# Joint Strassen chunks of a SwiGLU FFN: the shared product copied into PSUM by ScalarE instead of added twice by VectorE

### What does this kernel compute?

```python
def _ffn_half(x, g, w_gu, w_down):
    h = _rmsnorm(x, g)
    gate, up = jnp.split(h @ w_gu, 2, axis=-1)
    return (jax.nn.silu(gate) * up) @ w_down
...
for i in range(DEPTH):
    x = x + 0.5 * _ffn_half(x, norm_g[i, 0], ffn_w_gate_up[i, 0], ffn_w_down[i, 0])
    h = _rmsnorm(x, norm_g[i, 1])
    ...
    x = x + m.astype(x.dtype)
    x = x + 0.5 * _ffn_half(x, norm_g[i, 2], ffn_w_gate_up[i, 1], ffn_w_down[i, 1])
```

### Which lines change?

VectorE's sum of P1 with bank B is made another way. ScalarE copies P1 from bank A into bank B before P6 begins (SEED), and P6 no longer starts its bank afresh: it accumulates on the copy, and so do P7 and P4 behind it. ScalarE copies bank B to SBUF after P6 (U2) and again after P7 (U3). VectorE has four operations in a unit, C22, H1, C12 and H2, where it had seven. P2 of a unit joins P3 and P4 among the products of the next unit, since it may overwrite bank A's sum only after the copy. In the first two units of each FFN's series a matmul P0 of 364 columns is put ahead of P1, into bank B. The down projection goes round three banks instead of four, and all its matmuls have 364 columns, for which the last four columns of the third piece of the hidden tile are set to zero once in each series. Hunks that only number the semaphores, name buffers or call the new functions are left out.

```diff
@@ -464,24 +465,31 @@
             f, c, j, p = UNITS[w]
             A, B, C = self.banks(w)
             first = w == W0[f]
+            if w < W0[f] + 2:
+                product(w, "P0", None, B)
+                self.seed_need[w] = (self.pe_grp, len(self.gneed))
+            else:
+                self.seed_need[w] = self.bank_last[B]
             product(w, "P1", None, A)
-            product(w, "P6", None, B)
             if not first:
+                late(w - 1, "P2")
                 late(w - 1, "P4")
-            product(w, "P2", (self.a_w, self.aw[(w, "T1")]), A)
+            product(w, "P6", (self.a_w, self.aw[(w, "SEED")]), B)
             if not first:
                 late(w - 1, "P3")
-            product(w, "P7", (self.d_w, self.dw[(w, "U2")]), B)
             product(w, "P5", None, C)
-            self.bank_last[A] = (self.a_w, self.aw[(w, "C11")])
+            product(w, "P7", (self.a_w, self.aw[(w, "U2")]), B)
+            self.bank_last[A] = (self.a_w, self.aw[(w, "SG")])
             self.bank_last[B] = (self.d_w, self.dw[(w, "H1")])
             self.bank_last[C] = (self.d_w, self.dw[(w, "H2")])
 
         def late(w, nm):
             f, c, j, p = UNITS[w]
             A, B, C = self.banks(w)
-            if nm == "P4":
-                product(w, "P4", (self.d_w, self.dw[(w, "U3")]), B)
+            if nm == "P2":
+                product(w, "P2", (self.a_w, self.aw[(w, "SEED")]), A)
+            elif nm == "P4":
+                product(w, "P4", (self.a_w, self.aw[(w, "U3")]), B)
             else:
                 product(w, "P3", (self.d_w, self.dw[(w, "C22")]), C)
                 if p == 2:
...
@@ -492,16 +500,16 @@
             for i in range(2):
                 piece(("dn", f, c, BOTH, i), base + 4 + i)
             A, B, C = self.banks(w - 1)
-            free = (A, B, self.banks(w)[0], C)
+            free = (B, C, A) if w == W0[f] + 12 * len(JC[f]) - 1 else (A, B, C)
             self.xlast.update(self.xnew)
             for i, (h, m, p) in enumerate(JDOWN):
-                group(("down", f, c, h, m, p), self.d_x, add(f, c, h, m, p), free[i % 4])
+                group(("down", f, c, h, m, p), self.d_x, add(f, c, h, m, p), free[i % 3])
             for i in range(2):
                 ends(("dn", f, c, BOTH, i))
 
         def chunk_end(f, c, w):
-            late(w, "P4")
-            late(w, "P3")
+            for nm in ("P2", "P4", "P3"):
+                late(w, nm)
             joint_down(f, c, w)
 
         def series(f):
...
@@ -1195,17 +1201,19 @@
         first = w == W0[f]
         if p == 0:
             self.wait_piece(self.piece[("gu", f, c, BOTH, j)])
+        if w < W0[f] + 2:
+            self.pe_product(w, "P0")
         self.pe_product(w, "P1")
+        if not first:
+            self.pe_product(w - 1, "P2")
+            self.pe_product(w - 1, "P4")
         if p == 0:
             T.wait_ge(self.p_s, 4 * (w // 3) + 4)
         self.pe_product(w, "P6")
         if not first:
-            self.pe_product(w - 1, "P4")
-        self.pe_product(w, "P2")
-        if not first:
             self.pe_product(w - 1, "P3")
+        self.pe_product(w, "P5")
         self.pe_product(w, "P7")
-        self.pe_product(w, "P5")
 
     def pe_product(self, w, nm):
 
...
@@ -1216,14 +1224,14 @@
         a = self.wh[P % NWBF][:, :].rearrange("p (b k c) -> p b k c", b=4, k=4)
         s = self.sums[w // 3 % NSUM]
         x, t = self.xnh, self.T
-        lhs, rhs = {"P1": (a[:, 0], x[:, 0, 0:4]), "P2": (a[:, 1], x[:, 0, 4:8]), "P3": (s[:, 3], x[:, 1, 4:8]),
+        lhs, rhs = {"P0": (a[:, 0], x[:, 0, 0:4]), "P1": (a[:, 0], x[:, 0, 0:4]), "P2": (a[:, 1], x[:, 0, 4:8]), "P3": (s[:, 3], x[:, 1, 4:8]),
                     "P4": (a[:, 3], t[:, 3]), "P5": (s[:, 0], t[:, 0]), "P6": (s[:, 1], t[:, 1]),
                     "P7": (s[:, 2], t[:, 2])}[nm]
         g = self.g[(nm, w)]
         self.open(g)
-        for k in range(4):
-            mm = T.matmul(self.bank(g)[:, 0:psz], lhs[:, k, :], rhs[:, k, p0:p0 + psz],
-                          start=(nm in ("P1", "P6", "P5") and k == 0), stop=(k == 3), skip_group_check=True)
+        for k in range(1 if nm == "P0" else 4):
+            mm = T.matmul(self.bank(g)[:, 0:JW if nm == "P0" else psz], lhs[:, k, :], rhs[:, k, p0:p0 + (JW if nm == "P0" else psz)],
+                          start=(nm in ("P0", "P1", "P5") and k == 0), stop=(k == 3), skip_group_check=True)
         mm.then_inc(self.pe_grp, 1)
 
     def pe_joint_down(self, f, c):
...
@@ -1234,15 +1242,15 @@
         self.wait_piece(P + 1)
         wv = [self.wbf[(P + i) % NWBF][:, :].rearrange("p (k c) -> p k c", k=2) for i in range(2)]
         w = UNITS.index((f, c, 3, 0))
+        T.wait_ge(self.d_pad, f - 1)
         for h, m, p in JDOWN:
-            psz = JP[p][1]
             if (h, m) == (0, 0):
                 T.wait_ge(self.d_w, self.dw[(w + p, "H2")])
             g = self.g[("down", f, c, h, m, p)]
             self.open(g)
             for kk in range(4):
-                mm = T.matmul(self.bank(g)[:, 0:psz], wv[kk // 2][:, kk % 2, m * 128:(m + 1) * 128],
-                              self.hidj[:, kk, p, h, 0:psz], start=(kk == 0), stop=(kk == 3))
+                mm = T.matmul(self.bank(g)[:, 0:JW], wv[kk // 2][:, kk % 2, m * 128:(m + 1) * 128],
+                              self.hidj[:, kk, p, h, 0:JW], start=(kk == 0), stop=(kk == 3))
             mm.then_inc(self.pe_grp, 1)
 
     def pe_ffn_last(self):
...
@@ -1599,15 +1608,29 @@
             i = w % 2
             psz = JP[w % 3][1]
             A.wait_ge(self.pe_grp, self.done("P1", w))
+            A.wait_ge(*self.seed_need[w])
+            A.activation(self.bank(self.g[("P6", w)])[:, 0:psz], self.bank(self.g[("P1", w)])[:, 0:psz], AF.Copy).then_inc(self.a_w, 1)
+            if w > W0[f]:
+                self.act_gate1(w - 1)
+            A.wait_ge(self.pe_grp, self.done("P6", w))
             if w >= 2:
-                A.wait_ge(self.d_w, self.dw[(w - 2, "C21")])
-            A.activation(self.t1[i][:, 0:psz], self.bank(self.g[("P1", w)])[:, 0:psz], AF.Copy).then_inc(self.a_w, 1)
-            A.wait_ge(self.pe_grp, self.done("P2", w))
-            if w >= 2:
-                A.wait_ge(self.d_w, self.dw[(w - 2, "H1")])
-            A.activation(self.sg[i][:, 0:psz], self.bank(self.g[("P2", w)])[:, 0:psz], AF.Silu).then_inc(self.a_w, 1)
+                A.wait_ge(self.d_w, self.dw[(w - 2, "C12")])
+            A.activation(self.u2[i][:, 0:psz], self.bank(self.g[("P6", w)])[:, 0:psz], AF.Copy).then_inc(self.a_w, 1)
             if w > W0[f]:
                 self.act_gate2(w - 1)
+            A.wait_ge(self.pe_grp, self.done("P7", w))
+            if w >= 2:
+                A.wait_ge(self.d_w, self.dw[(w - 2, "H2")])
+            A.activation(self.u3[i][:, 0:psz], self.bank(self.g[("P7", w)])[:, 0:psz], AF.Copy).then_inc(self.a_w, 1)
+
+    def act_gate1(self, w):
+
+        A = self.nc.scalar
+        psz = JP[w % 3][1]
+        A.wait_ge(self.pe_grp, self.done("P2", w))
+        if w >= 2:
+            A.wait_ge(self.d_w, self.dw[(w - 2, "H1")])
+        A.activation(self.sg[w % 2][:, 0:psz], self.bank(self.g[("P2", w)])[:, 0:psz], AF.Silu).then_inc(self.a_w, 1)
 
     def act_gate2(self, w):
 
...
@@ -2066,10 +2090,12 @@
 
         V = self.nc.vector
         w = W0[f]
+        V.memset(self.hidj[:, :, 2, :, JP[2][1]:JW], 0.0).then_inc(self.d_pad, 1)
         for c in JC[f]:
             for j in range(4):
                 for p in range(3):
-                    self.dve_unit(w)
+                    if w > W0[f]:
+                        self.dve_unit(w - 1)
                     if j == 0 and p == 0 and w > W0[f]:
                         self.dve_joint_down(f, c - 1)
                     w += 1
...
@@ -2077,52 +2103,24 @@
     def dve_unit(self, w):
 
         V = self.nc.vector
-        f = UNITS[w][0]
-        i = w % 2
-        psz = JP[w % 3][1]
-        t1, u2, u3 = (z[i][:, 0:psz] for z in (self.t1, self.u2, self.u3))
-        b6 = self.bank(self.g[("P6", w)])[:, 0:psz]
-        b5 = self.bank(self.g[("P5", w)])[:, 0:psz]
-        V.wait_ge(self.pe_grp, self.done("P6", w))
-        V.wait_ge(self.a_w, self.aw[(w, "T1")])
-        V.tensor_tensor(u2, b6, t1, ALU.add).then_inc(self.d_w, 1)
-        if w > W0[f]:
-            self.dve_after(w - 1)
-        V.wait_ge(self.pe_grp, self.done("P7", w))
-        V.tensor_tensor(u3, b6, t1, ALU.add).then_inc(self.d_w, 1)
-        V.wait_ge(self.pe_grp, self.done("P5", w))
-        V.wait_ge(self.d_w, self.dw[(w, "U3")])
-        V.tensor_tensor(u3, b5, u3, ALU.add).then_inc(self.d_w, 1)
-        if w > W0[f]:
-            self.dve_hid2(w - 1)
-
-    def dve_after(self, w):
-
-        V = self.nc.vector
         f, c, j, p = UNITS[w]
         i = w % 2
         psz = JP[p][1]
-        t1, u2, sg = (z[i][:, 0:psz] for z in (self.t1, self.u2, self.sg))
+        u2, u3, sg = (z[i][:, 0:psz] for z in (self.u2, self.u3, self.sg))
```

(38 more changed lines are left out.)

### What does the profiler show before the change?

One profiled execution on the slowest core, in us unless ns is written; L12 is line 12 of the kernel. 1 busy time (PEld: TensorE's weight loads), 2 busy tenths in 40 slices (PEclk: granted clock), 3 DMA queues, 4 the chain that ended last, 5 costly groups with the idle time before them and its releaser, 6 DMA issues.

```text
span 3195.5 us, 64985 instructions; the slowest of 8 cores (3193.6 to 3195.5 us)
## 1 busy us (share of the span) xinstructions
PE 3162.2 (99%) x20956; PEld 2009.2 (63%) x20956; DVE 2325.7 (73%) x4943; ACT 814.9 (26%) x1538; POOL 776.9 (24%) x763
## 2 busy tenths in 40 slices
PE   8999999999999999999999999999999999999998
PEld 6666666666666666666666666666666666666665
DVE  7777677765677756687768888885767578888865
ACT  4222322233222223221222222221311222222216
POOL 0001310003200014455433222212321232222214
PEclk9999999999999999999999999999999999999999
DMA  8865787765587753545543222222454442222235
GB/s 184 159 96 94 120 149 127 124 104 100 91 149 124 117 84 56 83 74 87 82 71 49 41 41 39 39 39 46 74 79 69 73 64 38 40 39 38 38 54 146
DMA packets 186678, 265.30 MB, mean 83 GB/s; under 512 B 96368, under 2 KB 132848, under 8 KB 186352
## 3 DMA queue, kind: packets, MB, share of 16 engines
q0 software_dynamic: 52272, 189.32, 40.2%
q1 hardware_dynamic: 132448, 69.58, 8.8%
q10 hardware_dynamic: 1632, 2.23, 0.3%
HBM read 422.42 MB, written 30.06 MB: 142 GB/s over the span
## 4 chain that ended last, share of the span: by engine, by line
PE 94%; DVE 2%; POOL 1%; issue 1%; ACT 1%; DMA 1%; SPq 0%; DVEq 0%; ACTq 0%; POOLq 0%
PE ps L1107 39%; PE ps L1225 19%; PE ps L1336 14%; PE ps L1244 11%; PE ps L1174 4%; PE ps L1156 3%; PE ps L1481 2%; POOL sb_rstd L994 1%; DVE sb_xnh L1938 1%; DMA sb_x<-xT 1%; PE ps L1425 0%; PE ps L1299 0%; PE ps L1438 0%; PE ps L1402 0%; DVE sb_x L1983 0%
## 5 line engine op out<-in xcount | busy, mean ns | idle before, releaser
L1107 PE MATMUL ps<-sb_xnh,sb_wh 128*128 128x408 f16 (+1 forms) x6736 | 1049.5, 315 | 1.2 <-DVE sb_hid L2062 0.7
L1107 PEld LDWEIGHTS ps<-sb_xnh,sb_wh 128*128 128x128 f16 x6736 | 652.8, 98 | 365.2 <-issue 6.0
L1973 DVE TENSOR_TENSOR sb_hid<-ps,sb_tmp 128x408 bf16<-128x408 f32 (+1 forms) x424 | 222.5, 528 | 438.3 <-PE ps L1107 308.2
L930 POOL DMA_DIRECT2D sb_wh<-wpc x207 | 113.7, 549 | 1713.2 <-PE ps L1107 739.1
L1983 DVE SCALAR_TENSOR_TENSOR sb_x<-ps,sb_x 128x408 f32<-128x408 f32 (+1 forms) x960 | 467.7, 530 | 61.0 <-PE ps L1336 29.6
L1336 PE MATMUL ps<-sb_hid,sb_wbf 128*128 128x408 bf16 (+1 forms) x3072 | 478.6, 317 | 5.6 <-DVE sb_x L1983 5.4
L1707 ACT ACTIVATE sb_tmp<-ps 128x408 f32<-128x408 f32 (+1 forms) x424 | 194.9, 467 | 964.3 <-PE ps L1107 952.7
L1336 PEld LDWEIGHTS ps<-sb_hid,sb_wbf 128*128 128x128 bf16 x3072 | 299.4, 98 | 179.4 <-issue 10.0
L1244 PE MATMUL ps<-sb_hidj,sb_wbf 128*128 128x364 bf16 (+1 forms) x2304 | 356.2, 317 | 1.1 <-DVE sb_x L2134 1.1
L2134 DVE SCALAR_TENSOR_TENSOR sb_x<-ps,sb_x 128x364 f32<-128x364 f32 (+1 forms) x576 | 304.6, 535 | 43.9 <-DVE sb_x L2134 4.1
L1225 PE MATMUL ps<-sb_T,sb_sum 128*128 128x364 f16 (+1 forms) x1728 | 312.5, 317 | 0.0
(11 more groups left out here) (247 smaller groups left out, 3328.2 us busy)
## 6 DMA issues: line engine op xcount, KB each, us to landing
sb_wh<-wpc POOLq DMA_DIRECT2D x207, 512.0 KB, 6.8
sb_wbf<-wpc POOLq DMA_DIRECT2D x150, 512.0 KB, 8.6
sb_cs<-w_cs SPq DMA_DIRECT2D x20, 408.0 KB, 6.3
sb_x<-xT SPq DMA_DIRECT2D x8, 544.0 KB, 15.3
w_xs<-sb_xn SPq DMA_DIRECT2D x16, 272.0 KB, 6.9
sb_U<-w_xs SPq DMA_DIRECT2D x128, 34.0 KB, 4.1
sb_xn<-w_ys SPq DMA_DIRECT2D x128, 34.0 KB, 6.3
yT<-sb_x SPq DMA_DIRECT2D x8, 544.0 KB, 2.7
```

The lines of the kernel that those rows point to most:

```text
L930: G.dma_start(out=dst[p % NWBF][:, :], in_=self.d_wpc[self.piece_src[p]]).then_inc(self.ld_w[p % NWBF], 16)
L1107: mm = T.matmul(self.bank(g)[:, 0:nsz], w[:, k, :], xn[:, h, k, n0:n0 + nsz], start=(k == 0), stop=(k == KT - 1))
L1973: V.tensor_tensor(self.hid[:, j, n0:n0 + nsz], self.bank(self.g[("up", f, c, h, j, n)])[:, 0:nsz], self.tmp[u % 4][:, 0:nsz], ALU.mult).th ...
```

### How long did it take before?

| | kernel before |
| --- | --- |
| timed runs, us | 3197.2, 3197.75, 3562.65 |
| span of the profiled execution (the timed runs give its own time as 3197 to 3198), us | 3195.5 |
| TensorE matmul, busy | 3162.2 us, 99% |
| VectorE, busy | 2325.7 us, 73% |
| ScalarE, busy | 814.9 us, 26% |
| GpSimd, busy | 776.9 us, 24% |
| share of TensorE in the chain that ended last | 94% |
| granted TensorE clock, every core | 0.999 |

### What did the forecast say?

The prediction took TensorE to be the bound, already full: 1.9 us of added matmul work, less at most 0.8 us of removed waits, with all new hand-overs hidden, gave 3199 us, range 3195.5 to 3205.

### Did it help?

The edit hardly moved the run time (+0.27%).

The changed kernel took 3203.74 us (median of 15 runs; the kernel before 3197.12 us, also of 15). The ratio of the changed kernel to the one before is 1.0027, 95% interval 1.0014 to 1.004: slower, by about a quarter of a per cent. A few runs of either kernel, in which some cores had a lower TensorE clock, are left out of the ratio.

The account below looks back on a forecast made before the run.

Parts of the forecast that it names:

- TensorE is the bound, and at most 0.8 us can be won: In and around the two series TensorE never waits for VectorE's dropped operations; its waits, 0.6 and 0.2 us, cap the gain.
- 233 us come off VectorE: In each of 144 units VectorE drops three operations of 0.54 us apiece, 233 us in all.
- 1.9 us of added work: On TensorE, 1.3 us for the down projection's wider third piece plus 0.6 us for four P0 matmuls.
- All the new hand-overs are hidden: In units and down projections no new wait reaches TensorE; P6, U2 and U3 each have 0.4 us to spare.
- In the down projection a bank comes round after 1.83 us and is needed for about 1.55: In the down projection each bank returns after 1.83 us, is needed about 1.55 us, so its hand-over stays hidden.
- the term for hand-overs: Time TensorE loses to new waits in units and down projections: all expected hidden, so nothing was added to the sum.
- The strong way to slower: ScalarE's five ordered operations chain the products; TensorE stands 0.5 us in each of 144 units, 72 us, giving 3270; chance 0.03.

### Why was the prediction right on the added work and wrong on the hand-overs?

The main cause of the outcome: TensorE was already full. Of the 218 us that the change took off VectorE only 0.95 us came back, while it put 1.9 us of matmul work and, with that 0.95 us already taken off, 3.7 us of small gaps onto TensorE. With VectorE's three additions cut to one column in all but the first two units of each series, which leaves the other columns out of those sums and takes 158 us off VectorE, the kernel before took 3196.75 us against 3196.95. The changed kernel took 3198.1 us, against 3203.74, with a fourth bank for the down projection, three quarters of the added columns taken out of it again, and no wait for the copy in the first unit of each series (this leaves P1 out of three sums of that unit). Its two series were then 0.43 us longer than in the kernel before, where the changed kernel's were 5.6 us longer.

- **TensorE is the bound, and at most 0.8 us can be won.** The first half held: the lighter VectorE moved no matmul but those behind the gap in the last down projection of each series. The ceiling of 0.8 us was read too low. It was the sum of TensorE's waits up to 3065 us, which leaves out the same gap of the second series and all that hides in overlapping matmuls; by the matmul starts TensorE stood for 2.3 us in the two series, 1.46 of them in the last down projections. With four banks the changed kernel's gap there is 0.257 us where the kernel before had 0.731, so VectorE's relief did gain 0.47 us in each series. Going from four banks to three cost 0.62 us in the same place, and the gap came out at 0.875 us.
- **233 us come off VectorE.** It was 218.5 us of busy time. The sum took 0.54 us for each addition, but one that follows another at once can begin before the other's record ends (one began at 1862.24 us and took 0.54, the next began at 1862.70).
- **1.9 us of added work.** Right: 1.27 us for the wider down projections (12 times 0.106 us) and 0.62 us for four P0.
- **All the new hand-overs are hidden.** This step failed. For P6 the reckoning was made for a unit in the middle of a series: the copy ends 1.40 us after P1 begins, P6 is due after 1.83. There it held, with 0.46 us to spare where 0.4 was forecast. It was not made for the ends. The first unit of a series has no unit before it whose P2 and P4 could stand between P1 and P6, so TensorE stands for 0.92 us ahead of P6, and for 0.26 to 0.32 us ahead of P7, which waits for the second copy. That is 1.6 us in all beyond what the kernel before lost in these units. The first P0 of the first series stood 0.61 us for its bank.
- **In the down projection a bank comes round after 1.83 us and is needed for about 1.55.** This fits the traces, but the 0.28 us to spare are less than VectorE's pause of 0.43 us. The difference is 0.15 us, and the gaps were 0.14 to 0.16 us. The kernel before had such pauses (waits of VectorE for its own last addition: 4.1 us in ten, the longest 0.4), but with four banks a bank had 0.61 us more to come round, which hid them. Given a fourth bank, the changed kernel kept the pauses, lost eight of its nine gaps and took 3200.8 us. The kernel before, with a bank taken from its down projection and nothing else changed, took 3201.99 us.
- **The forecast itself.** It called for 1 to 2 us more than the kernel before, a change too small to measure; the measured ratio is 1.0027, interval 1.0014 to 1.004, a small loss clear of the noise. The time lay in the range. What was mis-sized is the term for hand-overs: zero was put in, and it was 3.7 us (1.60 + 0.61 + 1.24 + 0.29).
- **The strong way to slower**, ScalarE's operations holding TensorE for half a microsecond in each of 144 units, didn't happen: no product in the middle of a series waits for ScalarE.

### What carries over to other kernels?

When the bound engine has almost no gaps left, work taken off another engine is worth no more than those gaps, and the sum to make is that of what the change adds to the bound engine: extra instructions, wider ones, and waits. Reckon the hand-overs at the ends of a pipeline and with the longest pause that the profile shows on the partner engine, not only in the steady state with mean durations; a ring of buffers needs room for that pause. Where an engine's instructions overlap in the record, go by their start times and by the count in equal stretches: 521 for 523 told of wider matmuls and a gap that the busy share of 80.00 in 80 us hid.

### What did the runs show of the hardware?

- **Pauses of VectorE.** In both kernels VectorE stood still nine times for 0.43 to 0.45 us between additions in the down projections, with its input ready. In the two traces the pauses lie 255, 384, 385, 513, 1408 or 1535 of its recorded instructions apart (semaphore waits counted), a multiple of 128 give or take one. That points to something in the instruction stream, but no run here varied it, and the cause stays open. The Trainium skill (Runtime: NRT & Kernel Launch, section on instruction fetch mechanics) says that an engine refills its instruction memory in blocks of 256 instructions and that the cost is mostly hidden. Here 0.43 us wasn't hidden from VectorE, and the distances fit 128 and not 256.
- **Sums that start on ScalarE's data cost TensorE nothing.** Within the products of the changed kernel the matmuls of 364 columns start 154.2 ns apart on the mean, as in the kernel before, whether their first one adds to a copy or not.
- **What P0 and the padding are for.** The Trainium skill (PSUM — Partial Sum Buffer, section "PSUM: the matmul accumulator") states that a matmul which doesn't open its sum adds only where an earlier matmul has marked the element as written, that opening a sum clears these marks in the whole bank, and that ScalarE's and VectorE's writes leave them alone. By that, P0 marks 364 columns of bank B ahead of the first copies, and a down projection of 360 columns would leave four unmarked. No run here shows it. Where three quarters of the added columns were taken out again, the last groups of the third piece, the last users of each bank, kept 364 columns for this reason.
